# Handing x over a second time with channels on the partitions, and spreading the token factors by one fp32 matmul per tile

## The chip, the cores and the metric

The kernel runs on the 8 cores of one Trainium2 chip. Each core works on 4 of the 32 sequences and shares nothing with the others. The metric is the device time of the slowest core, in microseconds; the profile is that of the slowest core (core 7).

## The reference

One encoder layer over x of 32 x 2048 tokens x 1024 channels, in fp32. The part that the change touches is the first line, the scaling of each token by its own root mean square; its result h feeds one large product, and five parts of that go two ways.

```python
h = x * rsqrt(mean(x * x, axis=-1) + 1e-6) * pre_g          # one factor per token
u, v, g_a, z, g_b = split(h @ W_in, 5 parts of 512)
a = gelu(u) * (W_s LN(gelu(v)) + b_s) * silu(g_a)            # W_s mixes the 128 tokens of a chunk
b = (Re(DFT2(z)) @ W_f + b_f) * silu(g_b)                    # over all 2048 tokens of a sequence
x = x + rms_norm(concat(a, b) @ W_out, post_g)
```

## The kernel before

A sequence (in the code a batch, `b`) is cut into 4 blocks of 512 tokens, a block into 4 tiles of 128 tokens. The program writes all five engines' instruction lists out in one order; every engine works off its own list strictly in that order, and each instruction names the events it waits for. Tiles are numbered through, 64 on a core (`n`).

**Stage 1, per tile, in three steps.** `s1a` (line 301): ScalarE squares the tile with a running sum per token (line 313), GpSimd adds the epsilon (316) and takes the power -0.5 (318), and VectorE multiplies the tile by this factor and by 32 into bf16 `xb` (320); then the x load of tile n+3 is queued on SP (`s1_load`), which waits for the tile buffer that the scaling sets free. `s1b` (330): TensorE transposes the 8 pieces of 128 channels into one PSUM bank `pT` (335). `s1c` (340): ScalarE copies `pT` into the tile's columns of `hT`, the operand with channels on the partitions (346). There are two `hT`, one for each of two consecutive blocks.

**Stage 2, per block, 24 tasks** (`s2_tasks`, line 368), numbered 0 to 23: four z, four v, four u, four g_b and four g_a groups of 8 matmuls of 512 columns (line 357 is the helper that all matmuls but the transposes go through), then four gates (`gate_task`, line 447), each four 128-column matmuls, and behind them two VectorE instructions (lines 455 and 457) that free the gate's PSUM bank. Six banks `pM` go round. The z and v groups of a block need all of its `hT`: each waits for the eviction of the block's fourth tile.

**The order.** The stage 1 steps of the next block's four tiles are placed between the tasks of the current block by a table written out by hand (line 639): the number is the task behind which a step is emitted, the letter the step, and then the tile of the next block. The last block of a batch does this for the first block of the next batch.

```python
sched = {0: [("a", 0)], 2: [("a", 1)], 6: [("b", 0)], 8: [("a", 2)], 9: [("b", 1)], 10: [("c", 0)], 11: [("a", 3)],
         13: [("c", 1)], 14: [("b", 2)], 17: [("b", 3)], 18: [("c", 2)], 21: [("c", 3)]}
```

In the first batch the start differs. The first four tiles go through stage 1 ahead of everything, between the loads of the z columns of w_in and those of the other four column groups; VectorE casts each piece of w_in to bf16 (line 214), and these casts stand in its list ahead of all that follows. The first two blocks' z and v tasks come next (with a table of their own, line 653, for tiles 4 to 7), then their remaining tasks one after the other as one list of 32 (line 663, tiles 8 to 11; tile 11 comes behind the last gate), with the loads and casts of w_out (line 228, on ScalarE) mixed in.

**Behind the four blocks of a batch** come the Fourier tasks (`dft_tasks`, each of the first kind takes two `pM` banks at once) and the output tasks (`wout_tasks`), which reload x, add and store.

SP issues every load in one list. A load that waits for its buffer holds all loads behind it. Stores are issued by GpSimd.

Of the kernel before, what the change touches and what calls it, by code (L numbers as in the profile page):

```python
# [16 lines left out]
D = 1024  # L17
# [72 lines left out]
def build_program(NB, debug=False):  # L90
    nc = bass.Bass("TRN2", target_bir_lowering=False)

    def din(name, shape, dt=F32):
        return nc.dram_tensor(name, list(shape), dt, kind="ExternalInput").ap()
# [10 lines left out]
    wf_h = din("wf", [128, 512])  # L105
    bf_h = din("bf_col", [128, 4])
    csc_h = din("csc", [128, 384])
    ident_h = din("ident", [128, 128], BF16)
    da_h = din("da", [128, 4 * 4 * 2 * NJP], BF16)
    out_h = nc.dram_tensor("out", [NB, SEQ, D], F32, kind="ExternalOutput").ap()  # L110

    S = Sched()
    es = ExitStack()
    with es:
        def sb(name, shape, dt):
            return es.enter_context(nc.sbuf_tensor("s_" + name, list(shape), dt))
# [11 lines left out]
        ident = sb("ident", [128, 128], BF16)  # L128
# [8 lines left out]
        xb = [sb(f"xb{i}", [128, D], BF16) for i in range(2)]  # L137
        gv = [sb(f"gv{i}", [128, 512], F32) for i in range(2)]
        sga = [sb(f"sga{i}", [128, 512], BF16) for i in range(2)]
        pT = [ps(f"pT{i}", [128, 8, 128], BF16) for i in range(2)]  # L140
        pM = [ps(f"pM{i}", [128, 512], F32) for i in range(6)]

        zf = z_sb[:].rearrange("p a b -> p (a b)").bitcast(F32)
# [15 lines left out]
        xs_ring = Ring(3)  # L159
        xr_ring = Ring(4)  # L160
        ot_ring = Ring(4)
        xb_ring = Ring(2)
        gv_ring = Ring(2)
        sga_ring = Ring(2)
        dma_n = [0]
# [18 lines left out]
        e_ident = dma_load(ident[:], ident_h[:, :])  # L184
        late = {}

        def load_late():
# [45 lines left out]
        for k in range(8):  # L233
# [49 lines left out]
        def stat_release(kind, s, evs):  # L283
            stat_rings[kind][0].release(s, evs)
# [16 lines left out]
        def s1a(n):
            b, i = divmod(n, 16)
            blk, ii = divmod(i, 4)
            gblk = b * 4 + blk
            s, e_ld = s1_state.pop(n)
            if ii == 0:
                hs, hw = ht_ring.acquire()
                ht_cur[gblk] = [hs, hw, None]
            q, qw = xb_ring.acquire()
# [13 lines left out]
            stat_release("ssx", k_ss, [e_t])  # L323
            stat_release("tx", k_t, [e_r])
            stat_release("rx", k_r, [e_cv])
            xs_ring.release(s, [e_cv])
            s1_load(n + 3)
            s1_mid[n] = (q, e_cv)

        def s1b(n):  # L330
            q, e_cv = s1_mid.pop(n)
            t, tw = pt_ring.acquire()
            e_tr = None
# [3 lines left out]
            xb_ring.release(q, [e_tr])  # L337
            s1_mid[("c", n)] = (t, e_tr)

        def s1c(n):  # L340
            b, i = divmod(n, 16)
            blk, ii = divmod(i, 4)
            gblk = b * 4 + blk
            hs, hw, _ = ht_cur[gblk]
            t, e_tr = s1_mid.pop(("c", n))
# [396 lines left out]
def host_constants():  # L742
    j = np.arange(NJP, dtype=np.int64)
    p = np.arange(128, dtype=np.int64)
    da = np.zeros((128, 4, 4, 2, NJP), dtype=np.float64)
    for r in range(4):
        for t in range(4):
            s = 4 * (128 * t + p) + r
            ang = 2.0 * np.pi * ((s[:, None] * j[None, :]) % 2048) / 2048.0
            da[:, r, t, 0, :] = np.cos(ang) / 512.0  # L750
            da[:, r, t, 1, :] = np.sin(ang) / 512.0
    c = np.arange(128, dtype=np.int64)
    angc = 2.0 * np.pi * ((c[:, None] * c[None, :]) % 128) / 128.0
# [45 lines left out]
```

How the kernel before makes its waits and increments, by code:

```python
    def replay(self, eng, h):  # L52
        seen = {}
        for fn, ws, inc in self.ops[eng]:
            need = {}
            for (s, v) in ws:
                if seen.get(s, 0) >= v:
                    continue
                need[s] = max(need.get(s, 0), v)
            items = list(need.items())
            for (s, v) in items[:-1]:
                h.wait_ge(self.semh[s], v)
                seen[s] = v
            ins = fn(h)
            if items:
                s, v = items[-1]
                ins._wait_ge(self.semh[s], v)
                seen[s] = v
            if inc is not None:
                ins.then_inc(self.semh[inc[0]], inc[1])
```

## Time and profile before

| | |
|---|---|
| median of 3 runs | 1055.53 us (1054.89 to 1057.53) |
| the profiled execution, span of the slowest core | 1053.1 us |
| spans of the 8 cores in it | 1044.9 to 1053.1 us |
| TensorE busy | 958.1 us |
| VectorE, ScalarE, GpSimd busy | 495.9, 465.1, 272.2 us |
| moved by DMA on this core | 119.92 MB, mean 114 GB/s |

The span is taken from the first to the last instruction of the slowest core. A row of the timeline gives start, duration, engine, line, operation and tiles, how many equal instructions are merged into it, and in brackets the idle time of the engine ahead of it with the instruction that ended it. Matmul ends are modelled, so the end of a stretch of matmuls is less sure than its start. PEclk is the clock granted to TensorE as a share of its full 2.4 GHz; 0.50 is 1.2 GHz.

### The profile page before, as it was taken

To read this page: it belongs to the slowest core of one execution; us is meant where nothing else is said; L and a number is where in the kernel's file an instruction comes from. 1 tells how busy PE (TensorE), PEld (TensorE's weight loads), DVE (VectorE), ACT (ScalarE), POOL (GpSimd) and SP (SyncE) were. 2 spreads that over 40 slices of the span, in tenths; PEclk is the share of its full clock that TensorE was granted. 3 is DMA by queue.
4 is the path that set the end of the run, shared out by engine and by line. 5 is a ranking of instruction groups with operands and counts; after the bars stand their busy time and mean duration, and the time that the engine had idled before them with its cause. 6 is when DMAs were issued, how large, how long until landed. Compare 5 with 4: busy or idle time off the path is not lost.

```text
span 1053.1 us, 14066 instructions; the slowest of 8 cores (1044.9 to 1053.1 us)
## 1 busy us (share of the span) xinstructions
PE 958.1 (91%) x5394; PEld 510.6 (48%) x5394; DVE 495.9 (47%) x813; ACT 465.1 (44%) x877; POOL 272.2 (26%) x584
## 2 busy tenths in 40 slices
PE   2359969989999999999999999998999999998994
PEld 1124434448444544447544444457544445447642
DVE  2342322438575334337675325227676334227674
ACT  3233546641335556461235656552234655541231
POOL 1011212320343232220243222230243323210143
PEclk8669989999999999999999999999999999999998
DMA  6950344210685212110586121210387120000386
GB/s 198 266 176 19 101 144 136 81 40 1 221 294 177 68 40 64 58 41 1 170 285 225 60 62 42 63 56 2 141 296 244 40 80 21 1 1 1 106 302 232
DMA packets 36211, 119.92 MB, mean 114 GB/s; under 512 B 4656, under 2 KB 4784, under 8 KB 36016
## 3 DMA queue, kind: packets, MB, share of 16 engines
q1 hardware_dynamic: 26928, 85.46, 26.5%
q0 software_dynamic: 9216, 33.56, 8.0%
q8 instruction: 42, 0.69, 0.3%
q14 instruction: 25, 0.20, 0.1%
HBM read 85.45 MB, written 33.55 MB: 113 GB/s over the span
## 4 chain that ended last, share of the span: by engine, by line
PE 83%; DMA 7%; DVE 4%; ACT 3%; issue 1%; SPq 1%; POOL 1%; DVEq 0%; ACTq 0%
PE p_pM L357 81%; DMA s_guT<-w_in 3%; PE p_pT L335 2%; DMA s_xbuf<-w_out 2%; DMA s_sgbT<-w_in 1%; ACT s_hT L346 1%; DVE p_pM L455 1%; DVE s_guT L457 1%; SPq L171 1%; ACT s_sga L429 1%; DMA s_vnG<-x 1%; DVE s_xb L320 1%; ACT s_xb L313 0%; DMA s_xbuf<-x 0%; DMA out<-s_vnG 0%
## 5 line engine op out<-in xcount | busy, mean ns | idle before, releaser
L357 PE MATMUL p_pM<-s_hT,s_wi 128*128 128x512 bf16 x1536 | 341.0, 379 | 0.0
L357 PE MATMUL p_pM<-s_wi,s_hT 128*128 128x512 bf16 x1024 | 234.4, 388 | 15.1 <-ACT s_hT L346 15.1
L357 PEld LDWEIGHTS p_pM<-s_hT,s_wi 128*128 128x128 bf16 x1536 | 148.5, 98 | 171.0
L357 PEld LDWEIGHTS p_pM<-s_wi,s_hT 128*128 128x128 bf16 x1024 | 107.7, 107 | 129.9 <-ACT s_hT L346 17.5
L592 ACT ACTIVATE s_gv<-p_pM 128x512 f32<-128x512 f32 x128 | 75.2, 593 | 178.6 <-PE p_pM L357 178.6
L455 DVE SCALAR_TENSOR_TENSOR p_pM<-p_pM,s_cols,s_cst 128x512 f32<-128x512 f32 x64 | 48.2, 753 | 193.8 <-PE p_pM L357 193.8
L357 PE MATMUL p_pM<-s_wo,s_guT 128*128 128x512 bf16 x512 | 121.0, 379 | 0.0
L357 PE MATMUL p_pM<-s_wo,s_sgbT 128*128 128x512 bf16 x512 | 120.9, 379 | 0.0
L596 DVE TENSOR_TENSOR s_z_sb<-p_pM,s_postg 128x512 f32<-128x512 f32 x128 | 82.4, 686 | 76.2 <-ACT s_gv L592 76.2
L431 POOL TENSOR_TENSOR s_guT<-s_guT,s_sga 128x512 bf16<-128x512 bf16 x64 | 73.6, 1152 | 162.5 <-ACT s_sga L429 162.5
L320 DVE TENSOR_SCALAR s_xb<-s_xbuf,s_stt 128x1024 bf16<-128x1024 f32 x64 | 48.0, 753 | 102.0 <-POOL s_stt L318 95.8
L612 DVE SCALAR_TENSOR_TENSOR s_vnG<-s_z_sb,s_stt,s_vnG 128x1024 f32<-128x1024 f32 x64 | 81.5, 1275 | 5.6 <-DMA s_vnG<-x 5.5
L357 PE MATMUL p_pM<-s_DA,s_z_sb 128*128 128x257 bf16 x512 | 68.6, 294 | 13.7 <-DVE s_guT L457 13.4
L357 PEld LDWEIGHTS p_pM<-s_wo,s_sgbT 128*128 128x128 bf16 x512 | 50.1, 98 | 60.4
L335 PE MATMUL p_pT<-s_ident,s_xb 128*128 128x128 bf16 x512 | 41.2, 227 | 41.5 <-DVE s_xb L320 34.8
L357 PEld LDWEIGHTS p_pM<-s_wo,s_guT 128*128 128x128 bf16 x512 | 50.1, 98 | 59.6
L379 ACT ACTIVATE s_z_sb<-p_pM 128x512 bf16<-128x512 f32 x64 | 38.2, 597 | 82.1 <-PE p_pM L357 79.8
L313 ACT ACTIVATE s_xb<-s_xbuf 128x1024 bf16<-128x1024 f32 x64 | 67.3, 1053 | 6.7 <-PE p_pT L335 5.8
L429 ACT ACTIVATE s_sga<-p_pM 128x512 bf16<-128x512 f32 x64 | 38.1, 598 | 64.1 <-PE p_pM L357 62.9
L346 ACT ACTIVATE s_hT<-p_pT 128x1024 bf16<-128x1024 bf16 x64 | 65.0, 1019 | 1.6 <-PE p_pT L335 1.6
L403 DVE TENSOR_SCALAR s_vnG<-s_gv,s_stt 128x512 bf16<-128x512 f32 x64 | 35.0, 546 | 65.0 <-POOL s_stt L401 65.0
L357 PEld LDWEIGHTS p_pM<-s_DA,s_z_sb 128*128 128x128 bf16 x512 | 51.9, 105 | 28.1 <-DVE s_guT L457 15.7
(50 smaller groups left out, 830.5 us busy)
## 6 DMA issues: line engine op xcount, KB each, us to landing
s_xbuf<-x SPq DMA_DIRECT2D x64, 512.0 KB, 3.9
s_vnG<-x SPq DMA_DIRECT2D x64, 512.0 KB, 5.4
out<-s_vnG POOLq DMA_DIRECT2D x64, 512.0 KB, 5.3
s_sgbT<-w_in SPq DMA_DIRECT2D x24, 256.0 KB, 5.7
s_guT<-w_in SPq DMA_DIRECT2D x16, 256.0 KB, 5.3
s_xbuf<-w_out SPq DMA_DIRECT2D x8, 512.0 KB, 4.4
s_DA<-da SPq DMA_DIRECT2D x1, 2064.0 KB, 14.7
s_postg<-postg_bc SPq DMA_DIRECT2D x1, 512.0 KB, 15.5
```

The source lines that it names most:

```text
L313: e_sq = S.emit("act", lambda h: h.activation(out=xb[q][:], in_=xbuf[s][:], func=AF.Square, accum_out=stt[:, c_ss:c_ss + 1]), waits=[e_ld, ...
L320: e_cv = S.emit("dve", lambda h: h.tensor_scalar(out=xb[q][:], in0=xbuf[s][:], scalar1=stt[:, c_r:c_r + 1], scalar2=32.0, op0=ALU.mult, op ...
L335: e_tr = S.emit("pe", lambda h, k=k: h.transpose(out=pT[t][:, k, :], in_=xb[q][:, k * 128:(k + 1) * 128], identity=ident[:]), waits=[e_cv, ...
L346: e_ev = S.emit("act", lambda h: h.activation(out=hT[hs][:, :, ii * 128:(ii + 1) * 128], in_=pT[t][:, :, :], func=AF.Copy), waits=[e_tr, h ...
L357: e = S.emit("pe", lambda h, oap=oap, lhsT=lhsT, rhs=rhs, st=st, sp_=sp_: h.matmul(oap, lhsT=lhsT, rhs=rhs, start=st, stop=sp_), waits=(li ...
L379: e_ev = S.emit("act", lambda h: h.activation(out=z_sb[:, blk * 4 + r, :], in_=pM[p][:], func=AF.Copy), waits=[e_mm, z_ready.get(("A", b - ...
L429: e_s = S.emit("act", lambda h: h.activation(out=sga[a_][:], in_=pM[p][:], func=AF.Silu), waits=[e_mm, aw], sem=True)
L431: e_m = S.emit("pool", lambda h: h.tensor_tensor(out=guT[:, e, tok], in0=guT[:, e, tok], in1=sga[a_][:], op=ALU.mult), waits=[e_s, gu_read ...
L455: e_1 = S.emit("dve", lambda h: h.scalar_tensor_tensor(out=pv, in0=pv, scalar=lng[:, hh:hh + 1], in1=cb, op0=ALU.mult, op1=ALU.add), waits ...
L592: e_sq = S.emit("act", lambda h, dh=dh, j_=j_: h.activation(out=gv[j_][:], in_=pM[pp[dh]][:], func=AF.Square, accum_out=stt[:, c_ss + dh:c ...
L596: e_a = S.emit("dve", lambda h, dh=dh, cs_=cs_: h.tensor_tensor(out=ot[:, cs_], in0=pM[pp[dh]][:], in1=postg[:, cs_], op=ALU.mult), waits= ...
L612: e_fin = S.emit("dve", lambda h: h.scalar_tensor_tensor(out=xr, in0=ot, scalar=stt[:, c_r:c_r + 1], in1=xr, op0=ALU.mult, op1=ALU.add), w ...
```

## The change

x is handed to the kernel a second time, as `xt`, laid out by the host with channels on the partitions: per tile 128 partitions x 8 x 128 tokens, fp32. Per tile, the scaling on VectorE and the 8 transposes on TensorE are taken out. GpSimd multiplies an fp32 identity by the tile's 128 factors (`dg`, a diagonal matrix); one fp32 matmul of a 128x128 matrix filled with 32.0 by this diagonal puts 32 times the factor of token j into column j of all 128 partitions of `pT`; and VectorE multiplies the `xt` tile by it, the same 128 columns for all 8 pieces, and writes `hT` in bf16. So the step `c`, until now a copy on ScalarE, is a multiplication on VectorE at the same place of the order. The `xt` loads go through SP: two ahead of the w_in groups at the start, then that of tile n+2 behind step `c` of tile n. The buffer of an x tile is now set free by the squaring, not by the scaling. One more constant of 64 KB is loaded, and the identity is fp32. The tables of the order are unchanged.

```diff
-        pT = [ps(f"pT{i}", [128, 8, 128], BF16) for i in range(2)]
+        pT = [ps(f"pT{i}", [128, 128], F32) for i in range(2)]
...
+        def xt_load(n):
...
+            e = dma_load(xtb[s][:].rearrange("p a b -> p (a b)"), xt_h[b, i], waits=[w], sem=f"dxt{s}")
...
-            e_cv = S.emit("dve", lambda h: h.tensor_scalar(out=xb[q][:], in0=xbuf[s][:], scalar1=stt[:, c_r:c_r + 1], scalar2=32.0,
-                                                           op0=ALU.mult, op1=ALU.mult),
-                          waits=[e_r, e_sq], sem=True)
+            g_, gw_ = dg_ring.acquire()
+            e_dg = S.emit("pool", lambda h: h.tensor_scalar(out=dg[g_][:], in0=ident[:], scalar1=stt[:, c_r:c_r + 1], scalar2=None, op0=ALU.mult),
+                          waits=[e_r, gw_, e_ident], sem=True)
...
-            xs_ring.release(s, [e_cv])
+            xs_ring.release(s, [e_sq])
             s1_load(n + 3)
...
-            for k in range(8):
-                e_tr = S.emit("pe", lambda h, k=k: h.transpose(out=pT[t][:, k, :], in_=xb[q][:, k * 128:(k + 1) * 128], identity=ident[:]),
-                              waits=[e_cv, tw, e_ident], sem=True if k == 7 else None)
+            e_bc = S.emit("pe", lambda h: h.matmul(pT[t][:], lhsT=ones32[:], rhs=dg[g_][:], start=True, stop=True),
+                          waits=[e_dg, tw, e_ident], sem=True)
...
-            e_ev = S.emit("act", lambda h: h.activation(out=hT[hs][:, :, ii * 128:(ii + 1) * 128], in_=pT[t][:, :, :], func=AF.Copy),
-                          waits=[e_tr, hw], sem=True)
+            e_ev = S.emit("dve", lambda h: h.tensor_tensor(out=hT[hs][:, :, ii * 128:(ii + 1) * 128], in0=xtb[x_][:],
+                                                           in1=pT[t][:].unsqueeze(1).broadcast_to([128, 8, 128]), op=ALU.mult),
+                          waits=[e_bc, e_x, hw], sem=True)
             pt_ring.release(t, [e_ev])
+            xt_ring.release(x_, [e_ev])
+            xt_load(n + 2)
```

## Rows read from the trace of the kernel before

**Rows 1.** The page, part 1: engine, busy us, share of the span, instructions.

```profile
PE 958.1 (91%) x5394; PEld 510.6 (48%) x5394; DVE 495.9 (47%) x813; ACT 465.1 (44%) x877; POOL 272.2 (26%) x584
```

**Rows 2.** The page, part 4: the chain that ended last, by engine.

```profile
PE 83%; DMA 7%; DVE 4%; ACT 3%; issue 1%; SPq 1%; POOL 1%; DVEq 0%; ACTq 0%
```

**Rows 3.** The waits: who waited for whom, us in total, times, longest.

```profile
PE p_pM L357 <- ACT s_hT L346: 15.1, 13, 3.9
```

**Rows 4.** The chain in order of time, one block: start us, us, what.

```profile
350.46 0.45 PE p_pT L335 x8
```

**Rows 5.** Timeline of a seam: start us, us, instructions merged [idle before <-releaser].

```profile
354.19 1.06 PE L357 MATMUL p_pM<-s_wsTb,s_vnG 128*128 128x128 bf16 x16
...
354.62 0.76 DVE L455 SCALAR_TENSOR_TENSOR p_pM<-p_pM,s_cols,s_cst 128x512 f32<-128x512 f32 x1 [11.55 <-PE p_pM L357]
...
354.95 1.02 ACT L346 ACTIVATE s_hT<-p_pT 128x1024 bf16<-128x1024 bf16 x1
...
356.02 4.29 PE L357 MATMUL p_pM<-s_wi,s_hT 128*128 128x512 bf16 x19 [0.77 <-ACT s_hT L346]
...
357.56 0.75 DVE L455 SCALAR_TENSOR_TENSOR p_pM<-p_pM,s_cols,s_cst 128x512 f32<-128x512 f32 x1
```

**Rows 6.** Timeline of TensorE in the setup, line 255, in three narrow windows.

```profile
12.65 0.42 PE L255 MATMUL p_pM<-s_gv 128*128 128x128 f32 x1
...
13.70 0.50 PE L255 MATMUL p_pM<-s_gv 128*128 128x128 f32 x3
...
14.48 0.61 PE L255 MATMUL p_pM<-s_gv 128*128 128x128 f32 x4
```

**Rows 7.** Groups by line and shape: busy us, mean ns of one | idle before.

```profile
L457 DVE TENSOR_TENSOR s_guT<-p_pM,s_guT 128x512 bf16<-128x512 f32 x64 | 44.3, 692 | 6.5
...
L509 DVE TENSOR_TENSOR s_vnG<-p_pM,s_vnG 128x257 bf16<-128x257 f32 x64 | 27.0, 422 | 23.5 <-PE p_pM L357 23.4
...
L612 DVE SCALAR_TENSOR_TENSOR s_vnG<-s_z_sb,s_stt,s_vnG 128x1024 f32<-128x1024 f32 x64 | 81.5, 1275 | 5.6 <-DMA s_vnG<-x 5.5
...
L320 DVE TENSOR_SCALAR s_xb<-s_xbuf,s_stt 128x1024 bf16<-128x1024 f32 x64 | 48.0, 753 | 102.0 <-POOL s_stt L318 95.8 <-ACT s_hT L346 5.0 <-ACT s_xb L313 0.9
...
L431 POOL TENSOR_TENSOR s_guT<-s_guT,s_sga 128x512 bf16<-128x512 bf16 x64 | 73.6, 1152 | 162.5 <-ACT s_sga L429 162.5
```

**Rows 8.** Timeline, TensorE at the seams at 190 and 673.

```profile
190.44 1.92 PE L357 MATMUL p_pM<-s_wi,s_hT 128*128 128x512 bf16 x8 [1.72 <-ACT s_hT L346]
...
673.62 1.70 PE L357 MATMUL p_pM<-s_wi,s_hT 128*128 128x512 bf16 x7 [1.05 <-ACT s_hT L346]
```

**Rows 9.** Timeline, TensorE at the first entry of the Fourier stage.

```profile
230.29 1.07 PE L357 MATMUL p_pM<-s_DA,s_z_sb 128*128 128x257 bf16 x8 [1.44 <-DVE s_guT L457]
...
233.21 8.28 PE L357 MATMUL p_pM<-s_DA,s_z_sb 128*128 128x257 bf16 x48 [1.86 <-DVE s_guT L457]
```

**Rows 10.** Windows: length, busy us (instructions) of each engine, PEclk, DMA share, GB/s.

```profile
232.10:239.00 6.90, 5.79 (x28) 4.06 (x29) 4.19 (x10) 0.41 (x2) 0.00 (x0) 0.51 0.00 0
...
955.50:959.40 3.90, 3.90 (x21) 2.83 (x22) 2.09 (x6) 0.00 (x0) 0.00 (x0) 0.56 0.00 0
...
188.00:192.00 4.00, 2.29 (x21) 1.40 (x19) 3.59 (x6) 2.38 (x3) 1.18 (x2) 1.00 0.39 83
...
40.30:63.40 23.10, 0.00 (x0) 0.00 (x0) 14.32 (x30) 0.59 (x1) 0.72 (x2) 0.59 0.92 291
...
115.00:149.00 34.00, 25.52 (x162) 13.59 (x159) 13.13 (x19) 19.50 (x29) 9.29 (x14) 0.92 0.55 172
```

**Rows 11.** Cores: span and mean granted clock, of the slowest.

```profile
core 7: 1053.1 us, clock 0.960
```

**Rows 12.** Timeline, TensorE in the start and in the merged blocks.

```profile
63.41 1.04 PE L335 MATMUL p_pT<-s_ident,s_xb 128*128 128x128 bf16 x8 [23.15 <-DVE s_xb L320]
...
79.15 15.35 PE L357 MATMUL p_pM<-s_wi,s_hT 128*128 128x512 bf16 x64 [1.12 <-ACT s_hT L346]
...
142.91 0.64 PE L335 MATMUL p_pT<-s_ident,s_xb 128*128 128x128 bf16 x8 [4.73 <-ACT s_hT L346]
```

More of the change, by code:

```diff
@@ L107, in build_program @@
     csc_h = din("csc", [128, 384])
-    ident_h = din("ident", [128, 128], BF16)
+    ident_h = din("ident", [128, 128])
+    ones_h = din("ones32", [128, 128])
+    xt_h = din("xt", [NB, 16, 128, D])
     da_h = din("da", [128, 4 * 4 * 2 * NJP], BF16)
@@ L127, in build_program @@
         postg = sb("postg", [128, D], F32)
-        ident = sb("ident", [128, 128], BF16)
+        ident = sb("ident", [128, 128], F32)
+        ones32 = sb("ones32", [128, 128], F32)
+        dg = [sb(f"dg{i}", [128, 128], F32) for i in range(2)]
+        xtb = [sb(f"xtb{i}", [128, 8, 128], F32) for i in range(2)]
         cols = sb("cols", [128, 32], F32)
@@ L136, in build_program @@
         xbuf = [sb(f"xbuf{i}", [128, D], F32) for i in range(4)]
-        xb = [sb(f"xb{i}", [128, D], BF16) for i in range(2)]
+        xb = [sb(f"xb{i}", [128, D], BF16) for i in range(1)]
         gv = [sb(f"gv{i}", [128, 512], F32) for i in range(2)]
         sga = [sb(f"sga{i}", [128, 512], BF16) for i in range(2)]
-        pT = [ps(f"pT{i}", [128, 8, 128], BF16) for i in range(2)]
+        pT = [ps(f"pT{i}", [128, 128], F32) for i in range(2)]
         pM = [ps(f"pM{i}", [128, 512], F32) for i in range(6)]
@@ L161, in build_program @@
         ot_ring = Ring(4)
-        xb_ring = Ring(2)
+        xb_ring = Ring(1)
+        xt_ring = Ring(2)
+        dg_ring = Ring(2)
         gv_ring = Ring(2)
@@ L183, in build_program @@
         e_pconst = [e_c1, e_c2, e_c3, e_stz]
-        e_ident = dma_load(ident[:], ident_h[:, :])
+        e_ident = [dma_load(ident[:], ident_h[:, :]), dma_load(ones32[:], ones_h[:, :])]
         late = {}
@@ L295, in s1_load @@
             s1_state[n] = (s, e)
+        xt_state = {}
+        def xt_load(n):
+            if n >= n_units:
+                return
+            b, i = divmod(n, 16)
+            s, w = xt_ring.acquire()
+            e = dma_load(xtb[s][:].rearrange("p a b -> p (a b)"), xt_h[b, i], waits=[w], sem=f"dxt{s}")
+            xt_state[n] = (s, e)
         ht_cur = {}
@@ L319, in s1a @@
                          waits=[e_t, w_r], sem=True)
-            e_cv = S.emit("dve", lambda h: h.tensor_scalar(out=xb[q][:], in0=xbuf[s][:], scalar1=stt[:, c_r:c_r + 1], scalar2=32.0,
-                                                           op0=ALU.mult, op1=ALU.mult),
-                          waits=[e_r, e_sq], sem=True)
+            g_, gw_ = dg_ring.acquire()
+            e_dg = S.emit("pool", lambda h: h.tensor_scalar(out=dg[g_][:], in0=ident[:], scalar1=stt[:, c_r:c_r + 1], scalar2=None, op0=ALU.mult),
+                          waits=[e_r, gw_, e_ident], sem=True)
+            xb_ring.release(q, [e_sq])
             stat_release("ssx", k_ss, [e_t])
             stat_release("tx", k_t, [e_r])
-            stat_release("rx", k_r, [e_cv])
-            xs_ring.release(s, [e_cv])
+            stat_release("rx", k_r, [e_dg])
+            xs_ring.release(s, [e_sq])
             s1_load(n + 3)
-            s1_mid[n] = (q, e_cv)
+            s1_mid[n] = (g_, e_dg)
         def s1b(n):
-            q, e_cv = s1_mid.pop(n)
+            g_, e_dg = s1_mid.pop(n)
             t, tw = pt_ring.acquire()
-            e_tr = None
-            for k in range(8):
-                e_tr = S.emit("pe", lambda h, k=k: h.transpose(out=pT[t][:, k, :], in_=xb[q][:, k * 128:(k + 1) * 128], identity=ident[:]),
-                              waits=[e_cv, tw, e_ident], sem=True if k == 7 else None)
-            xb_ring.release(q, [e_tr])
-            s1_mid[("c", n)] = (t, e_tr)
+            e_bc = S.emit("pe", lambda h: h.matmul(pT[t][:], lhsT=ones32[:], rhs=dg[g_][:], start=True, stop=True),
+                          waits=[e_dg, tw, e_ident], sem=True)
+            dg_ring.release(g_, [e_bc])
+            s1_mid[("c", n)] = (t, e_bc)
         def s1c(n):
@@ L344, in s1c @@
             hs, hw, _ = ht_cur[gblk]
-            t, e_tr = s1_mid.pop(("c", n))
-            e_ev = S.emit("act", lambda h: h.activation(out=hT[hs][:, :, ii * 128:(ii + 1) * 128], in_=pT[t][:, :, :], func=AF.Copy),
-                          waits=[e_tr, hw], sem=True)
+            t, e_bc = s1_mid.pop(("c", n))
+            x_, e_x = xt_state.pop(n)
+            e_ev = S.emit("dve", lambda h: h.tensor_tensor(out=hT[hs][:, :, ii * 128:(ii + 1) * 128], in0=xtb[x_][:],
+                                                           in1=pT[t][:].unsqueeze(1).broadcast_to([128, 8, 128]), op=ALU.mult),
+                          waits=[e_bc, e_x, hw], sem=True)
             pt_ring.release(t, [e_ev])
+            xt_ring.release(x_, [e_ev])
+            xt_load(n + 2)
             ht_cur[gblk][2] = e_ev
@@ L631, in build_program @@
             s1_load(n_)
+            if n_ < 2:
+                xt_load(n_)
         win_group(1536, 512, "z")
@@ L754, in host_constants @@
     csc = np.concatenate([np.cos(angc), np.sin(angc), np.ones((128, 128))], axis=1).astype(np.float32)
-    ident = np.eye(128, dtype=np.float32).astype(ml_dtypes.bfloat16)
+    ident = np.eye(128, dtype=np.float32)
     return (np.ascontiguousarray(da.reshape(128, -1).astype(np.float32).astype(ml_dtypes.bfloat16)),
@@ L775, in make_in_maps @@
         "ident": ident,
+        "ones32": np.full((128, 128), 32.0, dtype=np.float32),
         "da": da,
@@ L780, in make_in_maps @@
         m = dict(shared)
-        m["x"] = np.ascontiguousarray(x[c * nb:(c + 1) * nb], dtype=f)
+        xc = np.ascontiguousarray(x[c * nb:(c + 1) * nb], dtype=f)
+        m["x"] = xc
+        m["xt"] = np.ascontiguousarray(xc.reshape(nb, 16, 128, 8, 128).transpose(0, 1, 4, 3, 2)).reshape(nb, 16, 128, D)
         maps.append(m)
```

## The prediction

> **What bounds the kernel now.** I read the engine totals first [rows 1]: TensorE is busy for 958.1 of 1053.1 us. The chain that ended last says the same from the end backwards: 83% of it is PE [rows 2]. So a microsecond that leaves TensorE's stream is a microsecond gained, and work that moves between ScalarE, VectorE and GpSimd costs nothing as long as TensorE doesn't come to wait for it. Next I look at what TensorE waits for: the list of waits has one steady entry, the eviction of hT by ScalarE, 13 times and 15.1 us in all [rows 3]. The transposes themselves take part of the stream, 8 in 0.45 us for each tile [rows 4].
>
> The place to look at is the seam between two blocks [rows 5]. The 16 small gate matmuls run from 354.19 to 355.25; the next block's first z matmul needs all four tiles of hT; the fourth eviction (c3) ends on ScalarE at 355.97; z starts at 356.02 after 0.77 us of idle time. Meanwhile VectorE works off the gates, two instructions each: the first gate from 354.62, the third from 357.56, so 1.47 us a gate. ScalarE has little to do at this point; VectorE begins a burst of four gates.
>
> **Part 1: TensorE, transposes out, one fp32 matmul in.** Removed: 0.45 us per tile [rows 4]. Added: one 128x128 fp32 matmul, which this trace has in its setup: the 8 of line 255 appear as 16 matmul instructions, two each. From 12.65 to 13.70 five starts lie 0.21 us apart; the three from 13.70 and the four from 14.48 last 0.50 and 0.61 us, which is one more start in 0.11 [rows 6], as it is when the half clock ends. So 0.22 us per fp32 matmul at the full clock, and 0.23 us saved per tile. The first 8 tiles lie in the start, which is taken separately; 56 x 0.23 = 12.9 us. Bounds: two instructions as short as two of today's transposes (0.11 us) would save 0.34 x 56 = 19 us; two at the slow distance (0.42) would save 0.03 x 56 = 2. I take 0.22: the same shape and type, back to back.
>
> **Part 2: ScalarE loses the eviction, VectorE loses the scaling and gains the eviction.** ScalarE isn't the bound, so its lost eviction gives nothing by itself. VectorE: minus 48.0 us (753 ns per tile [rows 7]), plus one tensor_tensor of 1024 fp32 elements per tile with one operand in PSUM. Its nearest rows are line 457 (512 elements, 692 ns) and line 509 (257 elements, 422 ns) [rows 7]: 270 ns for 255 elements, 1.06 ns each, so 692 + 512 x 1.06 = 1.23 us. Line 612, 1024 elements from SBUF, takes 1.275; I use 1.23; at most 1.275, at least twice line 457's slope alone (1024 x 1.06 = 1.09), which moves the sum below by no more than 14 x 0.14 = 2 us. Hidden for c0, c1 and c2 of a block (tasks 10, 13, 18): VectorE stands idle for 11.55 us ahead of the first gate [rows 5].
>
> Not hidden for c3. The schedule emits it behind task 21, the second gate. On ScalarE that meant nothing; on VectorE, in order, it means that c3 waits for gates 0 and 1 even though its matmul stands where the tile's transposes end today, at 350.91 [rows 4]. It starts when the third gate starts today, 2.94 us after the first gate (357.56 - 354.62), and z follows at 354.62 + 2.94 + 1.23 + 0.05 = 358.84 instead of 356.02: **2.82 us later**. The hole in TensorE becomes 355.25 to 358.84, 3.59 us instead of 0.77. Two seams differ: at 190 ScalarE was also held by a w_out cast and the hole is 1.72 us already, at 673 it is 1.05 [rows 8]; they lose 1.87 and 2.54. There are 10 ordinary seams (block 2 to 3 in the first batch, three in each of the others): 8 x 2.82 + 1.87 + 2.54 = **27.0 us**. Queued behind c3 are gates 2 and 3 alone, and their PSUM slots are asked for six groups later, some 7 us of z matmuls.
>
> At the last block of batches 0 to 2 the c3 of the next batch stands in the same place. TensorE's third Fourier group starts when line 457 of the fourth gate is done (at 233.21 [rows 9]), so it comes 1.2 us later: 3 x 1.2 = 3.6 us.
>
> **Part 3: the clock.** What a hole of 3.59 us does to the granted clock is in the trace: at all four entries of the Fourier stage TensorE has two holes, 1.44 and 1.86 us at the first [rows 9], and each time the granted clock falls to 0.5, the 1.2 GHz level. The first stretch costs 6.90 x 0.49 = 3.4 us, the last 3.90 x 0.44 = 1.7 [rows 10], and the two between (at 475 and 717) 1.7 each. A single hole of 1.72 us, at 190, left it at 1.00 [rows 8, 10]. 3.59 us in one piece is nearer to the four. I take the common price, 1.7 at each of the 10 seams: **17 us**; bounds 0 (the clock holds) and 34 (each like the first).
>
> The Trainium skill (TensorE: Matmul & The Clock Gate, Part 1, What's actually happening) says that for modelling the ramp's penalty is under 1% of a typical kernel's span, which here would leave at most 10.6 us for it and a sum below 28.3. The trace does not bear that out: the slowest core's mean granted clock is 0.960 today [rows 11], 4% below full.
>
> **Part 4: GpSimd, the queues, the start.** GpSimd gets one 128x128 fp32 scaling per tile. No row has it; it should lie between 0 and the 1.15 us of line 431, which has four times the elements and a second tensor [rows 7]. It lies ahead of a matmul that is emitted five or six tasks later, each 8 x 512 columns at 2.4 GHz, 1.7 us, so it costs 0 at either end. The chain to that matmul no longer passes VectorE.
>
> SP gets 64 loads of 512 KB more, each waiting for an eviction two tiles earlier; behind one stand the next x loads, which have two more tiles of lead. Between c0 and c2 lie eight tasks, 13.6 us; at 291 GB/s [rows 10] such a load moves in 1.8. In the steady blocks I cost this at 0. In the start it isn't free: xt0, xt1 and the constants (1.1 MB) go ahead of the w_in groups at the same 291 GB/s: +3.8 us on everything that waits for w_in. But today tile 4's scaling waits behind all w_in casts on VectorE and TensorE stands still for 23.15 us [rows 12]; afterwards the tile's matmul doesn't wait for that, and its transposes (1.04 us) and the fourth z group (8 x 512 columns at 1.2 GHz, 3.4 us) are done in that hole: -4.4. Four evictions for four scalings on VectorE there: 4 x (1.23 - 0.75) = +1.9. In the merged blocks TensorE waits 4.73 us for an eviction that ScalarE holds behind the w_out cast [rows 12]; that goes, but c11 then stands behind all four gates, two more than at an ordinary seam: -4.73 + 2 x 1.47 = -1.8. The start sums to -0.5. It is the roughest term; I take 0, with bounds of -8 (all 8.5 us in which PE is idle between 115 and 149 go [rows 10]) and +7 (the other four early loads, 2.1 MB, are not covered either).
>
> **Sum.** 27.0 + 3.6 + 17 - 12.9 + 0 = +34.7 us. The profiled span of 1053.1 becomes 1087.8. The median of the runs, 1055.53, lies 2.4 above the span; with the same 2.4 I forecast **1090 us**.
>
> **Rivals.**
> (a) The clock holds at the seams. For it: the 1.72 us hole. Against it: four out of four larger ones. 34.7 - 17 = +17.7: 1073 us.
> (b) Faster than before, by the start. If the w_in casts don't come later and TensorE uses its 23 us hole to the full, the second block starts where the casts end, 15.7 us earlier (63.41 to 79.15 [rows 12]), and the 8.5 us of the merged blocks go: -24. With the clock also holding it is 17.7 - 24 = -6.3: 1049 us. It decides only from a start that gives more than 17.7 us; against it, the second block needs four evictions that still follow the casts on VectorE.
> (c) The change doesn't do what it says: the fp32 matmul takes as much of TensorE as the transposes did. With 0.45 us each the 12.9 us are gone: 1103 us. The setup rows speak against it.
> (d) Every seam costs the clock 3.4: +17, 1107 us. One of four was like that.
> (e) The clock falls at some seams only: with 6 of 10 at 1.7 it costs 10.2, 1083 us. For it: the seams have one hole, the four falls had two. The 1% of the Trainium skill's page on the clock gate would end about there, at most 1084.
>
> **Chances.** Forecast 0.48, (a) 0.17, (b) 0.05, (c) 0.07, (d) 0.08, (e) 0.15. For the range I leave out (b), the lower part of (a) and the far ends of (c) and (d): 1068 to 1110. Slower by over 0.3%, about what a measurement of this kernel can tell from no change, in all cases but (b) and a piece of (a) in which parts 1 and 4 also come to their best ends (27 + 3.6 - 19 - 8 = +3.6): slower 0.91, same 0.04, faster 0.05.
>
> **What would show it.** In the profile of the changed kernel: TensorE's steady wait names VectorE's hT line, about 3.6 us at each seam; the timeline there shows gate, gate, eviction, gate, gate on VectorE; the granted clock dips to 0.5 behind most seams; the eviction takes 1.2 us; the fp32 pair takes 0.22 us of the stream. The prediction is wrong if z starts within 2 us of the first gate, if the clock holds, or if the second block starts well before 79 us.

## The result and the profile after

The changed kernel takes 1107.79 us in the median of five runs, the kernel before 1057.53 in five runs beside it: the ratio is 1.0459 [1.0433, 1.0485], 4.6% slower. (In two of the five, at 1192 and 1216 us, one die had a lower clock than the other; the ratio is of the other three, 1105.08 to 1107.79 us.) The forecast was 1090, the range 1068 to 1110. The profiled execution has a span of 1104.1 us on its slowest core, against 1053.1 before.

The page of the changed kernel, part 1 (engine, busy us, share of the span, instructions) and part 4 (the chain that ended last, by engine), to be held against [rows 1, 2]:

```profile
PE 959.5 (87%) x5010; PEld 502.3 (45%) x5010; DVE 522.8 (47%) x813; ACT 406.6 (37%) x813; POOL 315.4 (29%) x648
...
PE 79%; DMA 9%; DVE 9%; issue 1%; SPq 1%; ACT 0%; POOL 0%; DVEq 0%; ACTq 0%
```

TensorE has 384 instructions less and is still as long busy as before, since it runs longer at the half clock (the mean granted clock of the slowest core is 0.938 where it was 0.960); VectorE now holds 9% of the chain where it had 4%. The waits (engine and tile <- engine and tile: us in all, times, longest) say where:

```profile
PE p_pM L377 <- DVE s_hT L363: 56.5, 13, 7.7
...
PE p_pM L377 <- DVE s_guT L477: 16.8, 8, 3.0
```

The first is the successor of [rows 3]: the same 13 waits, on VectorE now, 56.5 us instead of 15.1. Ten of them are the seams. The timeline of one, to be read against [rows 5] (start us, duration us, engine, line, operation, merged instructions [idle before <-releaser]):

```profile
366.50 1.06 PE L377 MATMUL p_pM<-s_wsTb,s_vnG 128*128 128x128 bf16 x16
...
366.92 0.76 DVE L475 SCALAR_TENSOR_TENSOR p_pM<-p_pM,s_cols,s_cst 128x512 f32<-128x512 f32 x1 [7.61 <-PE p_pM L377]
...
367.79 0.69 DVE L477 TENSOR_TENSOR s_guT<-p_pM,s_guT 128x512 bf16<-128x512 f32 x1
368.39 0.75 DVE L475 SCALAR_TENSOR_TENSOR p_pM<-p_pM,s_cols,s_cst 128x512 f32<-128x512 f32 x1
369.25 0.69 DVE L477 TENSOR_TENSOR s_guT<-p_pM,s_guT 128x512 bf16<-128x512 f32 x1
369.86 1.21 DVE L363 TENSOR_TENSOR s_hT<-s_xtb,p_pT 128x1024 bf16<-128x1024 f32 x1
...
371.21 2.30 PE L377 MATMUL p_pM<-s_wi,s_hT 128*128 128x512 bf16 x5 [3.66 <-DVE s_hT L363]
```

Gate, gate, eviction, and only then z: 3.66 us of idle TensorE at each of the ten seams.

Behind the seam the clock. The windows view, eight microseconds from the first z matmul of each seam in order; five of the ten rows (stretch, length, busy us of PE, PEld, DVE, ACT, POOL, then PEclk, DMA share, GB/s):

```profile
203.00:211.00 8.00, 8.00 (x31) 3.72 (x32) 2.57 (x4) 3.77 (x7) 1.36 (x3) 0.82 0.61 198
371.20:379.20 8.00, 7.99 (x25) 3.31 (x26) 2.59 (x4) 2.24 (x4) 1.37 (x3) 0.67 0.47 115
...
708.40:716.40 8.00, 7.99 (x32) 3.77 (x33) 2.59 (x4) 3.56 (x6) 1.37 (x3) 0.83 0.47 128
876.60:884.60 8.00, 7.99 (x38) 4.12 (x38) 2.59 (x4) 4.47 (x8) 2.12 (x5) 1.00 0.42 134
916.70:924.70 8.00, 7.95 (x24) 3.21 (x25) 2.62 (x4) 2.24 (x4) 1.36 (x3) 0.63 0.40 116
```

Behind nine of the ten seams of this core part of the stretch is at 1.2 GHz. TensorE is busy all through, so (1 - clock) x 8 is what the half clock cost in each; the ten values are 1.44, 2.64, 1.68, 1.36, 2.64, 1.68, 1.36, 0, 2.96 and 1.68: 17.4 us.

To place the whole difference I use two landmarks that every execution has, the first and the last run of line 477 (457 before), the instruction that ends a gate, as a mean over the 8 cores:

| | before | after | difference |
|---|---|---|---|
| first gate | 114.4 | 128.0 | +13.6 |
| from first to last gate | 834.5 | 871.5 | +37.0 |
| behind the last gate | 100.7 | 101.2 | +0.5 |
| span, mean of the cores | 1049.6 | 1100.7 | +51.1 |

The part between the gates was forecast at 34.7 and lost 37.0 (it holds the merged blocks too, whose -1.8 the forecast had put into its term for the start). The start was forecast at 0 and lost 13.6. In what follows these three pieces are called start, middle and tail; a time in us from a ratio is the ratio times 1057.5, the kernel before on the chip of the result, as each run was compared with the kernel before on its own chip.

### The profile page after: what moved, and what is told of

The parts are those of the page before. It is cut to its first block, busy times and chain, and to the rows that moved or that the text cites. A ratio compares the mean times of both kernels' runs of the same rounds, so it can differ in the third digit from the quotient of the medians.

```text
span 1104.1 us, 13479 instructions; the slowest of 8 cores (1097.9 to 1104.1 us)
## 1 busy us (share of the span) xinstructions
PE 959.5 (87%) x5010; PEld 502.3 (45%) x5010; DVE 522.8 (47%) x813; ACT 406.6 (37%) x813; POOL 315.4 (29%) x648
## 3 DMA queue, kind: packets, MB, share of 16 engines
q1 hardware_dynamic: 36288, 119.12, 36.6%
## 4 chain that ended last, share of the span: by engine, by line
PE 79%; DMA 9%; DVE 9%; issue 1%; SPq 1%; ACT 0%; POOL 0%; DVEq 0%; ACTq 0%
PE p_pM L377 77%; DMA s_guT<-w_in 3%; DVE s_guT L477 3%; DVE p_pM L475 3%; DVE s_hT L363 2%; DMA s_vnG<-x 2%; DMA out<-s_vnG 2%; PE p_pT L351 1%; DMA s_xtb<-xt 1%; DMA s_sgbT<-w_in 1%; SPq L178 1%; DMA s_xbuf<-x 1%; DVE s_vnG L632 0%; DVE s_vnG L529 0%; DVE s_vnG L531 0%
## 5 line engine op out<-in xcount | busy, mean ns | idle before, releaser
L377 PE MATMUL p_pM<-s_wi,s_hT 128*128 128x512 bf16 x1024 | 250.9, 407 | 57.6 <-DVE s_hT L363 56.5
L377 PEld LDWEIGHTS p_pM<-s_wi,s_hT 128*128 128x128 bf16 x1024 | 111.3, 110 | 186.7 <-issue 82.9
L363 DVE TENSOR_TENSOR s_hT<-s_xtb,p_pT 128x1024 bf16<-128x1024 f32 x64 | 76.6, 1216 | 62.4 <-PE p_pT L351 42.4
L417 DVE BATCH_NORM_STATS2 s_stt<-s_gv 128x6 f32<-128x512 f32 x64 | 44.1, 689 | 127.6 <-ACT s_gv L411 127.6
L399 ACT ACTIVATE s_z_sb<-p_pM 128x512 bf16<-128x512 f32 x64 | 38.2, 598 | 130.4 <-PE p_pM L377 128.7
L377 PE MATMUL p_pM<-s_DA,s_z_sb 128*128 128x257 bf16 x512 | 68.3, 292 | 17.6 <-DVE s_guT L477 16.8
L619 POOL TENSOR_TENSOR s_stt<-s_stt 128x1 f32<-128x1 f32 x64 | 12.0, 188 | 196.5 <-ACT s_gv L612 196.3
L449 ACT ACTIVATE s_sga<-p_pM 128x512 bf16<-128x512 f32 x64 | 38.2, 598 | 72.8 <-PE p_pM L377 71.5
```

The costliest lines, as they stand in the source:

```text
L363: e_ev = S.emit("dve", lambda h: h.tensor_tensor(out=hT[hs][:, :, ii * 128:(ii + 1) * 128], in0=xtb[x_][:], in1=pT[t][:].unsqueeze(1).broa ...
L377: e = S.emit("pe", lambda h, oap=oap, lhsT=lhsT, rhs=rhs, st=st, sp_=sp_: h.matmul(oap, lhsT=lhsT, rhs=rhs, start=st, stop=sp_), waits=(li ...
L399: e_ev = S.emit("act", lambda h: h.activation(out=z_sb[:, blk * 4 + r, :], in_=pM[p][:], func=AF.Copy), waits=[e_mm, z_ready.get(("A", b - ...
L417: e_bs_ = S.emit("dve", lambda h: h.bn_stats(out=stt[:, c_bs:c_bs + 6], in_=gv[g_][:]), waits=[e_g, w_bs], sem=True)
L449: e_s = S.emit("act", lambda h: h.activation(out=sga[a_][:], in_=pM[p][:], func=AF.Silu), waits=[e_mm, aw], sem=True)
```

## The experiments

My theory: the seam loses because c3 stands behind two gates in VectorE's list, and the hole takes the clock down behind it; the start loses because the early xt loads stand ahead of the w_in groups in SP's list. The rivals: the xt loads themselves (512 KB more per tile) hold the seam or the stream back; the loss of clock comes from something else than the hole; the fp32 matmul costs more of the stream than 0.22 us; an eviction of 1.2 us is simply too long wherever it stands.

### c3 behind the first gate

```diff
-                 13: [("c", 1)], 14: [("b", 2)], 17: [("b", 3)], 18: [("c", 2)], 21: [("c", 3)]}
+                 13: [("c", 1)], 14: [("b", 2)], 17: [("b", 3)], 18: [("c", 2)], 20: [("c", 3)]}
```

> The changed kernel with the step c of a block's fourth tile emitted behind task 20 (the first gate) instead of 21. If c3 waits for the gates on VectorE, the hole in TensorE at each of the 10 seams shrinks by one gate, 1.47 us, from 3.66 to 2.2, which gives 14.7 us; if the clock falls only behind the larger hole, another 17 us come back: 1076 us. If the clock falls behind a hole of 2.2 us as well: 1093. If the seams are not what the kernel lost (the extra 33.5 MB of loads, or VectorE's load as a whole): 1105 or more.

Measured: 1081.3 us, ratio 1.0249 [1.0233, 1.0266], 22 us less than the changed kernel. A seam in the timeline:

```profile
360.36 0.76 DVE L475 SCALAR_TENSOR_TENSOR p_pM<-p_pM,s_cols,s_cst 128x512 f32<-128x512 f32 x1 [7.79 <-PE p_pM L377]
...
361.83 1.21 DVE L363 TENSOR_TENSOR s_hT<-s_xtb,p_pT 128x1024 bf16<-128x1024 f32 x1
...
363.19 5.09 PE L377 MATMUL p_pM<-s_wi,s_hT 128*128 128x512 bf16 x15 [2.20 <-DVE s_hT L363]
```

The hole shrinks by one gate, 3.66 - 2.20 = 1.46 us, ten times 14.6. The rest lies between the two cases that I had written down, all of the clock back or none: in windows of 12 us from the end of the gate matmuls, the slowest core loses clock at 7 of the 10 seams, 1.68 us each, 11.8 in all, where the changed kernel loses 20.2 by the same windows (they begin in the hole and also count half clock in which nothing ran; the 17.4 above count from the first z matmul). So the price of a place behind a gate is a gate, and the clock is a second price that a hole of 2.2 us pays at most seams.

### c3 ahead of the gates

```diff
-                 13: [("c", 1)], 14: [("b", 2)], 17: [("b", 3)], 18: [("c", 2)], 21: [("c", 3)]}
+                 13: [("c", 1)], 14: [("b", 2)], 17: [("b", 3)], 18: [("c", 2)], 19: [("c", 3)]}
```

> The same with c3 emitted behind task 19, ahead of all gates. VectorE is idle there, so z can follow the gate matmuls without a hole: 10 x 3.66 = 36.6 us, the clock's 17.4 us (sum of the dips in the ten stretches of 8 us behind the seams) and 3.6 us at three entries of the Fourier stage come back: 1050 us. If the seams are not the cause, it stays above 1090.

Measured: 1045.28 us, ratio 0.9902 [0.9889, 0.9916]. The waits, and a seam in the timeline:

```profile
PE p_pM L377 <- DVE s_hT L363: 18.9, 3, 7.7
```

```profile
355.05 1.22 DVE L363 TENSOR_TENSOR s_hT<-s_xtb,p_pT 128x1024 bf16<-128x1024 f32 x1 [4.18 <-PE p_pT L351]
...
358.23 1.06 PE L377 MATMUL p_pM<-s_wsTb,s_vnG 128*128 128x128 bf16 x16
358.65 0.76 DVE L475 SCALAR_TENSOR_TENSOR p_pM<-p_pM,s_cols,s_cst 128x512 f32<-128x512 f32 x1 [2.38 <-PE p_pM L377]
...
359.12 12.25 PE L377 MATMUL p_pM<-s_wi,s_hT 128*128 128x512 bf16 x56
```

All ten waits at seams are gone: the eviction runs in VectorE's idle time, ends 2.4 us ahead of the first gate, and z starts with no idle time at all. No core loses clock behind any of the ten seams. The eviction takes 1.22 us as before and all 64 xt loads are there, so neither its length nor the loads made the seam. The middle is 812.6 us, 58.9 shorter than in the changed kernel (holes 36.6, clock 17.4, the Fourier entries 3.4: 57.4) and 21.9 shorter than before the change: 12.9 of the transposes and 8.9 of the idle time that the seams already had ([rows 5, 8]: 8 x 0.77 + 1.72 + 1.05) are 21.8. That the two meet to a tenth is luck, since the merged blocks (0.9 us, below) lie in the middle too. The first gate stands at 126.1, so the start is not mended by this.

### The hole filled with matmuls

```diff
+                    if ti == 23 and blk < 3:
+                        pf_, wf_ = pm_ring.acquire()
+                        e_f = mm_group(None, [(pM[pf_][:], wsTb[:, 0, :], wi[:, 0, 0:512], True, True) for _ in range(16)], [wf_])
+                        pm_ring.release(pf_, [e_f])
```

> The changed kernel with 16 matmuls of 512 columns, whose result nobody reads, put on TensorE behind the last gate of each of the 10 seams: 16 x 0.216 = 3.46 us of the 3.66 us hole are filled, and z starts no later than before. If the hole is what lowers the granted clock, the dips behind the seams are gone and 17 us come back: 1090 us. If the dips have another cause or cost nothing on the path, it stays at 1108.

Measured: 1083.88 us, ratio 1.0280 [1.0261, 1.0300], 19 us less than the changed kernel, with 16 more matmuls at each seam. The timeline there:

```profile
360.23 1.06 PE L377 MATMUL p_pM<-s_wsTb,s_vnG 128*128 128x128 bf16 x16
...
361.12 3.62 PE L377 MATMUL p_pM<-s_wi,s_wsTb 128*128 128x512 bf16 x15
...
364.94 12.25 PE L377 MATMUL p_pM<-s_wi,s_hT 128*128 128x512 bf16 x55 [0.21 <-DVE s_hT L363]
```

and two stretches behind seams in the windows view:

```profile
362.00:374.00 12.00, 11.74 (x54) 5.68 (x54) 5.41 (x8) 4.64 (x9) 3.05 (x7) 1.00 0.34 97
404.00:416.00 12.00, 11.74 (x55) 5.71 (x54) 3.77 (x6) 6.50 (x11) 2.73 (x6) 1.00 0.46 132
```

z starts 4.29 us behind the first gate on VectorE, exactly as in the changed kernel (364.94 - 360.65 here, 371.21 - 366.92 there); only what TensorE does meanwhile differs. The granted clock stays at 1.00 behind all ten seams on all cores, and the middle is 16.5 us shorter, against 17.4 read from the windows. The rest of the 19 us lies in the start and the tail. That separates the two prices of the hole: about 17 us are the clock that idle time took.

### The xt loads behind the w_in loads

```diff
-            xt_load(n + 2)
+            if n in (2, 3):
+                xt_late.append(n + 2)
+            else:
+                xt_load(n + 2)
...
+        for n_ in xt_late:
+            xt_load(n_)
```

> The changed kernel with the xt loads of tiles 4 and 5, which stand ahead of the w_in loads in SP's list and wait for the evictions of tiles 2 and 3, put behind the w_in loads. The bytes are the same. If the start lost its time to SP standing in these waits (the first load of the v columns goes out at 38.46 instead of 30.46 us), the loads go out some 9 us earlier and the first gate comes 8 to 9 us earlier: 1099 us. If the bytes alone were the cause, nothing changes: 1108.

Measured: 1097.57 us, ratio 1.0396 [1.0380, 1.0412]. The added loop stands behind the last group of w_in loads. First, what it mends: the start of the changed kernel, loads on SP, evictions and the last w_in cast on VectorE.

```profile
29.02 9.41 SPq L178 DMA_DIRECT2D s_xtb<-xt  x3
...
36.84 1.22 DVE L363 TENSOR_TENSOR s_hT<-s_xtb,p_pT 128x1024 bf16<-128x1024 f32 x1 [3.03 <-DMA s_xtb<-xt]
...
38.46 1.38 SPq L178 DMA_DIRECT2D s_sgbT<-w_in  x3
...
75.37 0.49 DVE L221 TENSOR_SCALAR s_wi<-s_guT,s_cols 128x512 bf16<-128x512 f32 x1 [3.03 <-DMA s_guT<-w_in]
```

and the same loads and cast in this kernel:

```profile
29.20 1.84 SPq L178 DMA_DIRECT2D s_sgbT<-w_in  x3
...
58.62 0.91 SPq L178 DMA_DIRECT2D s_xtb<-xt  x2
...
63.80 0.49 DVE L221 TENSOR_SCALAR s_wi<-s_guT,s_cols 128x512 bf16<-128x512 f32 x1 [0.37 <-DMA s_guT<-w_in]
```

In the changed kernel three xt issues take SP from 29.02 to 38.43, because the last of them waits for the eviction that ends at 38.06, which itself waits for an xt load to land. The v columns of w_in stand behind it and go out at 38.46; here they go out at 29.20, and the last cast comes at 63.80 instead of 75.37 (62.21 in the kernel before). The first gate moves from 128.0 to 119.8. Four other kernels of this study leave the start as it is in the changed kernel and have the first gate at 125.4 to 126.2, so some 2 us of the 128.0 belong to that one execution, and the move is worth 6 to 8 us; by the ratio it is 7. It leaves 5.4 of the start's 13.6. The rest of VectorE's list behind the casts, here:

```profile
66.13 0.55 DVE L427 TENSOR_SCALAR s_vnG<-s_gv,s_stt 128x512 bf16<-128x512 f32 x1 [1.03 <-POOL s_stt L425]
66.59 1.22 DVE L364 TENSOR_TENSOR s_hT<-s_xtb,p_pT 128x1024 bf16<-128x1024 f32 x1
...
72.79 0.69 DVE L421 BATCH_NORM_STATS2 s_stt<-s_gv 128x6 f32<-128x512 f32 x1 [2.62 <-ACT s_gv L415]
...
75.19 1.21 DVE L364 TENSOR_TENSOR s_hT<-s_xtb,p_pT 128x1024 bf16<-128x1024 f32 x1
```

The second block's evictions (line 364) stand behind the casts and also among the layer norms of the first block's v groups (lines 421 to 427), which wait for ScalarE and GpSimd.

### The fp32 matmul twice

```diff
+            S.emit("pe", lambda h: h.matmul(pT[t][:], lhsT=ones32[:], rhs=dg[g_][:], start=True, stop=True),
+                   waits=[e_dg, tw, e_ident])
             e_bc = S.emit("pe", lambda h: h.matmul(pT[t][:], lhsT=ones32[:], rhs=dg[g_][:], start=True, stop=True), sem=True)
```

> The changed kernel with the fp32 matmul of each tile issued twice into the same bank. If it takes 0.22 us of TensorE's stream, 56 tiles on the path cost 12.3 us more: 1120 us where the changed kernel has 1108. If its weight loads don't hide (0.43 us), 24 us more: 1132. If it lies in holes of TensorE anyway, nothing: 1108.

Measured: 1111.2 us, ratio 1.0523 [1.0503, 1.0544], 7 more than the changed kernel and not the 12 that I expected. By the time alone this says nothing for either price. The chain does (start us, us, what); the first line is the changed kernel's, the second fence this kernel's:

```profile
348.73 0.22 PE p_pT L351 x2
```

```profile
347.78 0.22 PE p_pT L351 x2
348.00 0.22 PE p_pT L353 x2
```

Each fp32 matmul takes 0.22 us of the stream in two instructions, the second like the first: 56 x 0.22 = 12.3 us for the middle. The middle grew by 8.0. The clock gave the difference back: in the windows of 12 us behind all fourteen groups of gates (seams and Fourier entries) this kernel loses 21.6 us as a mean of its cores, the changed kernel 28.1, 6.5 less, with holes as long as before (54.8 us in 13 waits). The cores of this one execution differ, too: in windows of 8 us from the first z matmul the ten seams cost between 7.6 and 17.5 us. 12.3 - 6.5 = 5.8 against 8.0: the price is settled by the chain, the time only to some 2 us.

### The kernel before, with its copy on VectorE

```diff
-            e_ev = S.emit("act", lambda h: h.activation(out=hT[hs][:, :, ii * 128:(ii + 1) * 128], in_=pT[t][:, :, :], func=AF.Copy),
+            e_ev = S.emit("dve", lambda h: h.tensor_copy(out=hT[hs][:, :, ii * 128:(ii + 1) * 128], in_=pT[t][:, :, :]),
```

> The kernel before with one edit: the copy from pT to hT (the step c) on VectorE instead of ScalarE, at the same places; transposes, scaling and loads stay. If the step's place behind two gates on VectorE is what costs, and a copy of 1024 elements takes VectorE about 1.2 us, the ten seams lose 27 us, the clock 17, three Fourier entries 3.6: some 1100 us without any xt load and without any gain on TensorE. If the copy takes half as long, 7 us less. If the seams' loss comes from the xt loads or the fp32 operand, it stays at 1055.

Measured: 1102.7 us, ratio 1.0445 [1.0427, 1.0464]. Its group (busy us, mean ns of one | idle before), its wait, and z at one seam in the timeline:

```profile
L346 DVE COPY s_hT<-p_pT 128x1024 bf16<-128x1024 bf16 x64 | 43.7, 685 | 21.9 <-PE p_pT L335 21.9
...
PE p_pM L357 <- DVE s_hT L346: 41.7, 13, 6.5
```

```profile
368.70 3.79 PE L357 MATMUL p_pM<-s_wi,s_hT 128*128 128x512 bf16 x9 [3.13 <-DVE s_hT L346]
```

One instruction of the kernel before moved to another engine, no xt, no fp32 matmul, transposes kept, and it loses as much as the whole change. The copy is 0.53 us shorter than the changed kernel's multiplication (685 against 1216 ns), and the seam's hole is shorter by as much, 3.13 us against 3.66. The middle is 872.4 us, 37.9 longer than before. So the loss at the seam belongs to the place in VectorE's order, and nothing else in the change is needed for it. Its start is late too, the first gate at 122.7, 8.3 behind the kernel before, without a single xt load, which the expectation did not have: the w_in casts end as early as before (62.1 us as a mean of the cores, 61.8 before), but the second block's evictions now stand in VectorE's list behind them, among the scalings and the layer norms of the v groups, and from the last cast to the second block's first z matmul it takes 22.6 us instead of 16.3.

### All of it together

c3 behind task 19, the xt loads behind w_in, and the same move for the last tiles of the merged blocks:

```diff
-                        21: [("a", 11)], 23: [("c", 9)], 24: [("b", 10)], 27: [("b", 11)], 28: [("c", 10)], 31: [("c", 11)]}
+                        21: [("a", 11)], 23: [("c", 9)], 24: [("b", 10)], 26: [("c", 10)], 27: [("b", 11), ("c", 11)]}
```

> The changed kernel with three moves: c3 behind task 19, the xt loads of tiles 4 and 5 behind the w_in loads, and in the merged list of the first two blocks c10 and c11 behind entries 26 and 27, ahead of its last gates (instead of 28 and 31). The first alone gave 1045; the second brought the first gate 8.2 us earlier (mean of the cores); the third should close the 7.7 us hole ahead of the third block's first z matmul to under 1 us. If the three add up: 1030 us. If the third block is held by the w_out casts on ScalarE as well, the third gives nothing: 1037. Before: 1055.

Measured: 1031.72 us, ratio 0.9773 [0.9756, 0.9790], faster than both kernels. Page and wait:

```profile
PE 941.8 (91%) x5010; PEld 499.3 (48%) x5010; DVE 523.7 (51%) x813; ACT 406.4 (39%) x813; POOL 314.0 (30%) x648
...
PE p_pM L381 <- DVE s_hT L364: 15.9, 3, 7.1
```

As means of the cores the start is 119.5 (+5.1 on the kernel before), the middle 807.6 (-26.9), the tail 100.2 (-0.5). What remains of the waits lies in the start and in the merged blocks, where the third block's z still waits 4.01 us, though I had expected under 1: in the chain there, c11 waits for its xt load to land.

## Why the prediction was right in its direction and 18 us short

**Part 1, the transposes: right.** 0.22 us for the fp32 pair against 0.45, read in the chain and again with the matmul doubled. With c3 ahead of the gates the middle agrees: 21.9 us less, against 12.9 and the 8.9 of idle time removed. Rival (c) is out.

**Part 2, the seam: right to a tenth of a microsecond.** The eviction was put at 1.23 us; its group in the changed kernel reads

```profile
L363 DVE TENSOR_TENSOR s_hT<-s_xtb,p_pT 128x1024 bf16<-128x1024 f32 x64 | 76.6, 1216 | 62.4 <-PE p_pT L351 42.4 <-DMA s_xtb<-xt 20.0
```

The hole was put at 3.59 and is 3.66; ten of them less the 8.9 of before are 27.7 us where the sum had 27.0. The Fourier entries were put at 3.6: their wait, [rows 9] among it, is 16.8 us where it is 13.4 with c3 ahead of the gates, which is 3.4. That the cause is the place behind two gates is shown from three sides: one gate less takes 1.46 us from each hole, both gates less take all of it, and the copy alone, moved to VectorE in the kernel before, makes a hole of its own length plus the two gates.

**Part 3, the clock: right in size, by a rougher reason than I gave.** 17 us forecast, 17.4 read at the seams, 16.5 given back in the middle when the hole was filled. But 1.7 per seam is no constant: nine of ten fell, and the cost of one was 1.36 to 2.96 us. Rivals (a), (d) and (e) were each true of some seams; the sum came out at the forecast because one seam that held and three that paid more balanced, and that is luck. With the fp32 matmul doubled, holes of the same length cost 6.5 us less in all, which nothing in the trace of before would have let me see: a forecast of this term carries at least that uncertainty. The seams alone cost 17.4 of 1104 us, 1.6%, in this trace. The 0.960 of the trace of before [rows 11], from which the prediction read a loss of 4%, is no price: it also counts time in which TensorE has no work, as from 40.30 to 63.40, at 0.59 [rows 10]. The Trainium skill (TensorE: Matmul & The Clock Gate, Part 1, What's actually happening) puts the ramp's penalty under 1% of a typical kernel's span, and says so of the warm-up at a kernel's start; the 1.6% here are falls in mid-kernel, for which it was no bound.

**Part 4, GpSimd and the steady queues: right.** The scaling takes

```profile
L338 POOL TENSOR_SCALAR s_dg<-s_ident,s_stt 128x128 f32<-128x128 f32 x64 | 39.5, 618 | 11.3 <-POOL s_stt L335 10.5 <-PE p_pM L377 0.7
```

618 ns, between the bounds of 0 and 1.15 us; in the middle no matmul comes late for it. The xt loads cost nothing in the steady blocks: with c3 ahead of the gates they are all there and no seam waits.

**Part 4, the start: wrong, and it is the step that failed.** I took 0 with bounds of -8 and +7; it was +13.6 in the profiled execution, +11 to +12 in the four others with the same start. Two things went wrong, both of the kind that the sum had treated correctly at the seam. First, I costed the early xt loads by their bytes (+3.8 us) and not by what they wait for. SP works off one list; the load of tile 5 waits for the eviction of tile 3, and the v columns of w_in stand behind it. That is 8.0 us on the first of those loads (38.46 against 30.46 in the trace of before), and taking the two loads out of their way gave 6 to 8 us back. Second, I let the fourth z group and the transposes run in TensorE's hole of 23 us [rows 12], a gain of 4.4 against +1.9 for the longer evictions. But the second block can't start before its four evictions, and these now stand in VectorE's list behind the w_in casts and among the layer norms of the v groups; I had named the casts against rival (b), and the layer norms not at all. TensorE in the changed kernel:

```profile
79.44 0.80 PE L351 MATMUL p_pT<-s_dg,s_ones 128*128 128x128 f32 x2 [26.27 <-DVE s_hT L363]
80.03 5.09 PE L377 MATMUL p_pM<-s_wi,s_hT 128*128 128x512 bf16 x16
87.78 0.49 PE L351 MATMUL p_pT<-s_dg,s_ones 128*128 128x128 f32 x2 [2.67 <-DVE s_hT L363]
93.59 6.62 PE L377 MATMUL p_pM<-s_wi,s_hT 128*128 128x512 bf16 x23 [5.32 <-DVE s_hT L363]
```

The wait of 26.27 us is for a PSUM bank that an eviction behind the casts has to free; so the hole didn't become shorter, it became one of VectorE. The waits of 2.67 and 5.32 us come behind the casts. Cut at the last w_in cast and at the second block's first z matmul, the start reads (us, mean of the cores):

| | before | after | xt loads behind w_in | kernel before, copy on VectorE |
|---|---|---|---|---|
| the last w_in cast ends | 61.8 | 72.6 | 64.3 | 62.1 |
| from there to the second block's first z | 16.3 | 17.3 | 17.3 | 22.6 |
| from there to the first gate | 36.3 | 38.1 | 38.2 | 38.0 |

So of the 13.6 us, 10.8 are later casts, and 8.3 of these go with the two loads. The 2.5 that stay stand where the sum had +3.8 for the bytes ahead of w_in; that the bytes are their cause was not tested. The second row grows by 1.0 where I had 2.5 less. The third grows by 1.8, and that is the clock, for TensorE stands still for 0.1 us in it: half clock costs 2.2 us there as a mean of the cores, 0.4 before. I did not try a start with these evictions ahead of the casts and the layer norms, so what such an order would give back is not shown.

In the merged blocks the step held in outline: the wait of 4.73 us [rows 12] is gone and the hole ahead of the third block's z grew from 3.88 to 7.73 us, 0.9 us less in all where I had 1.8.

With the start at +13.6 the sum would have been 34.7 + 13.6 = 48.3, and the span grew by 51.0. The rest, 2.3 us in the middle and 0.5 in the tail, is less than what the clock differs by between two kernels with the same holes. By the ratio the change costs 48.5 us, 13.8 more than the sum; the other 4 of the 18 us lie in the level of the runs (the kernel before took 1057.5 beside the changed one, the forecast was built on 1055.5, and 1107.8 is the slowest of the three runs in the ratio), not in the change.

## What to carry to other kernels

When an operation moves to another engine at the same place of a written order, look up what stands ahead of it in the new engine's list, not how long it is: here 1.2 us of work left TensorE idle for 3.7 us per block where it had been 0.8, and emitting it two tasks earlier turned 4.6% slower into 1% faster. A hole in TensorE has two prices, its length and the clock behind it, and a load has two as well, its bytes and whatever stands behind it in the queue while it waits for its buffer.

## What the runs showed of the hardware that I had not expected

- The loss of clock behind a hole comes in steps, and equal holes don't cost the same: in windows of 12 us from the end of the gate matmuls it is 0, 1.68 or 3.36 us. Behind holes of 3.66 us it fell at nine of ten seams, with the same three values in the same order, on 7 of the 8 cores, and at all ten on the eighth; behind holes of 2.20 us at 7 of 10 on every core; behind the single 1.72 us of before it held [rows 8, 10].
- Matmuls whose result nobody reads kept the clock at 1.00 behind every seam, and were worth 16.5 us of the middle without z starting any earlier behind the gates.
- VectorE copies a 128x1024 bf16 tile out of PSUM in 685 ns where ScalarE's copy took 1.02 us [rows 5]; moved to VectorE, at the same place, the faster instruction made the kernel 4.5% slower.
